# Two filler banks exchanged in the first retention chunks, and the load of w_b asked for later

**Trace summary.** The page is one execution under the profiler, slowest core; times in us unless marked ns, Lnnn a source line. Parts: engine busy times, 40 slices in busy tenths (PEclk is TensorE's granted clock), DMA queues, the critical chain, the costliest instruction groups (busy, mean ns, idle before and its releaser), DMA issues.

```text
span 871.4 us, 14972 instructions; the slowest of 8 cores (869.9 to 871.4 us)
## 1 busy us (share of the span) xinstructions
PE 809.0 (93%) x4784; PEld 404.8 (46%) x4872; DVE 452.5 (52%) x1082; ACT 391.0 (45%) x682; POOL 341.5 (39%) x364
## 2 busy tenths in 40 slices
PE   0079999999998999999999999999999999999996
PEld 0045445555554554545444444444444444444443
DVE  2457525787777867758533442344255412333436
ACT  3589746898567555546542122122212221222222
POOL 0136524665667846657310302211153143232333
PEclk9999999999999999999999999999999999999999
DMA  8988952230092000001210755326007170034143
GB/s 255 288 277 181 217 118 92 74 109 11 10 158 55 5 8 5 7 1 25 50 26 10 134 99 90 55 50 98 1 12 134 39 155 1 24 117 149 52 143 144
DMA packets 23425, 75.80 MB, mean 87 GB/s; under 512 B 2859, under 2 KB 9131, under 8 KB 21686
## 3 DMA queue, kind: packets, MB, share of 16 engines
q0 software_dynamic: 5328, 27.27, 19.6%
q1 hardware_dynamic: 18022, 47.59, 17.3%
HBM read 93.72 MB, written 8.39 MB: 117 GB/s over the span
## 4 chain that ended last, share of the span: by engine, by line
PE 87%; DMA 6%; issue 2%; ACT 1%; DVE 1%; POOL 1%; SPq 1%; DVEq 0%; POOLq 0%; ACTq 0%
PE P L350 65%; PE P L719 6%; PE P L742 6%; DMA wt<-ada_w 4%; DMA cm<-rope 2%; PE P L383 2%; PE P L436 2%; PE P L405 2%; PE P L498 1%; PE P L609 1%; PE P L522 1%; PE P L600 1%; PE P L601 1%; PE P L586 0%; PE P L419 0%
## 5 line engine op out<-in xcount | busy, mean ns | idle before, releaser
L350 PE MATMUL P<-xmt,vb 128*128 128x512 bf16 x1252 | 281.1, 379 | 1.5
L350 PEld LDWEIGHTS P<-xmt,vb 128*128 128x128 bf16 x1280 | 124.7, 98 | 149.4
L350 PE MATMUL P<-wt,xmt 128*128 128x512 bf16 x665 | 155.3, 382 | 5.0 <-ACT xmt L799 3.8
L350 PE MATMUL P<-xmt,wt 128*128 128x512 bf16 x490 | 116.0, 379 | 4.5 <-DVE tm L1125 3.4
L1559 POOL TENSOR_TENSOR kz<-tm,wt 128x1024 bf16<-128x1024 f32 x16 | 45.7, 2857 | 160.1 <-DVE wt L1367 160.1
L350 PEld LDWEIGHTS P<-wt,xmt 128*128 128x128 bf16 x688 | 65.7, 98 | 76.6 <-issue 6.2
L350 PEld LDWEIGHTS P<-xmt,wt 128*128 128x128 bf16 x512 | 49.0, 98 | 58.6 <-issue 3.6
L1330 DVE TENSOR_TENSOR wt<-P,wt 128x512 f32<-128x512 f32 x32 | 22.1, 692 | 83.5 <-ACT wt L979 83.5
L979 ACT ACTIVATE wt<-P 128x512 f32<-128x512 f32 x32 | 19.1, 597 | 94.7 <-PE P L350 94.7
L350 PE MATMUL P<-vb,wt 128*128 128x512 bf16 x256 | 59.8, 379 | 0.0
L719 PE MATMUL P<-kz,vb 128*128 128x512 bf16 x250 | 59.5, 379 | 0.3
(11 more groups left out here) (186 smaller groups left out, 1198.2 us busy)
## 6 DMA issues: line engine op xcount, KB each, us to landing
kz<-x SPq DMA_DIRECT2D x24, 512.0 KB, 8.3
wt<-x SPq DMA_DIRECT2D x24, 512.0 KB, 5.2
vb<-w_conv POOLq DMA_DIRECT2D x16, 512.0 KB, 10.1
out<-wt SPq DMA_DIRECT2D x15, 512.0 KB, 3.0
st<-ada_w SPq DMA_DIRECT2D x2, 2048.0 KB, 13.7
wt<-ada_w SPq DMA_DIRECT2D x2, 2048.0 KB, 28.5
vb<-w_mix POOLq DMA_DIRECT2D x8, 512.0 KB, 11.6
cm<-rope SPq DMA_DIRECT2D x33, 64.0 KB, 4.5
```

The lines of the kernel that those rows point to most:

```text
L350: ins = e.matmul(pf(b)[:, 0:wid], lhsT=lhs_(k), rhs=rhs_(k), start=(k == 0), stop=(k == 7))
```

**Old kernel.**

| | us |
|---|---|
| median of 3 runs | 874.11 (874.02 to 874.13) |
| the profiled execution's own time | 873.43 |
| its span, slowest of 8 cores | 871.4 (others from 869.9) |
| TensorE matmul busy | 809.0 (93%) |
| VectorE busy | 452.5 (52%) |
| ScalarE busy | 391.0 (45%) |
| GpSimd busy | 341.5 (39%) |

**Computes.**

```
xm = rmsnorm(x) * (1 + scale) + shift
h, bg, cg, za, q, k, v, zb, ga, gb = split(xm @ w_in)
q, k = rope2d(q), rope2d(k)
ret  = bidir_retention(q, k, v, ...)          # 16 chunks of 128 tokens per core
  # per chunk: scores = (q k^T) * mask;  out = scores v + (decayed q) state
y_a  = (silu(za) * bg * dwconv(cg * h)) @ w_a
y_b  = (silu(zb) * groupnorm(ret)) @ w_b
out  = rmsnorm(x + gate * ((sigmoid(ga) * y_a + sigmoid(gb) * y_b) @ w_out))
```

**Change tried.** In chunks 1 to 3 the two fillers exchange banks: the first takes the first bank of the previous chunk's outputs, the second takes bank 5. The load of w_b, which GpSimd issued right behind that of w_gb ahead of chunk 0, is issued in chunk 2 behind the normalization factors that GpSimd makes there.

```diff
@@ fillers()
         if n < 4:
             qbank[n + 2] = 5 if n else 7
-            banks = (5, RET_PAIR[n - 1][0]) if n else (6, 5, 6)
+            banks = (RET_PAIR[n - 1][0], 5) if n else (6, 5, 6)
             e = [g + (banks[i],) for i, g in enumerate(early[n]) if g]
             fill[n] = [[], e[0:1], e[1:], [], []] if n else [e[0:1], e[1:2], [], [], e[2:]]
@@ pool(e)
             weights("wgb", wgb, wgb_d)
-            e.wait_ge(S["v_mm"], 32)
-            weights("wb", wb, wb_d)
             bstate(0)
             query(1)
@@ pool(e), for n in range(NCH)
+                if n == 2:
+                    e.wait_ge(S["v_mm"], 32)
+                    weights("wb", wb, wb_d)
                 if n >= 12:
```

**Outcome.** The kernel needs nearly the same time, 0.14% more.

With both changes the kernel takes 875.31 us (median of 20 runs) against 874.06 us before (20 runs): ratio 1.0014, 95% interval 1.0007 to 1.002. It is slower by 1.2 us; 873.0 us was forecast. The profiled execution took 875.22 us with a span of 873.3 us.

What follows compares the result with a forecast made beforehand. The prediction took TensorE to set the kernel's end. Gains of 0.25 us in chunk 1 and 0.95 us in chunk 2, 1.2 us, less about 0.1 us for the next query, gave 873.0 us, range 872.2 to 874.1.

Steps and rivals of the forecast that it cites:

- the chain to the factors that chunk 4 waits for: Chunk 4's normalization starts when GpSimd's factors arrive, at 279.88 us; TensorE waits 0.41 us; hangs on chunk 3's start.
- the sentence on the other side: Next query waits 0.3 us in three chunks; w_b's load and issue delay factors or rope table 0.8 us: 874.6 us.

**Why the prediction was wrong.**

**What was forecast.** The first filler of chunks 1 to 3 would start 0.25, 0.95 and 0.3 us earlier; the third gain would be lost, because chunk 4 waits for a normalization that hangs on the start of chunk 3; moving w_b would help by keeping the rope table on time; the next query would lose about 0.1 us; so the kernel would gain about 1.1 us. It lost 1.2 us.

**The main cause of the loss.** The issue of the w_b load was put on GpSimd right ahead of its 64x1024 state product, which has no slack to VectorE. It takes 0.64 us of GpSimd, with 0.30 us ahead of it, and so pushes the product over VectorE's addition of the query (the last step of its rotation). The addition took 1.24 us instead of 0.43 us, and the normalization that chunk 4 waits for started 11.65 us behind the scores of chunk 3 instead of 10.69 us. With the load moved alone that distance was 11.24 us and the loop's first five chunks took 48.27 us instead of 47.71 us; with the bank exchange alone, on a core whose rope table came in time, it was 10.80 us and 47.39 us; with both 48.20 us; with the same bytes in two issues 12.17 us and 48.76 us. On every core that kept its clock chunk 5 begins 11.5 us behind that normalization, so every delay of it goes into the loop undiminished.

**The step that failed.** The prediction took the chain to the factors that chunk 4 waits for as fixed to the start of chunk 3 and put the moved load into its sum without any cost; it named the issue on GpSimd only in the sentence on the other side, at 0.8 us together with a late rope table. That sentence had the mechanism, though not the collision on VectorE: the delay is 0.96 us. The issue time could be read before: in the kernel before, GpSimd's issues of w_gb and of w_b stand in the timeline with 0.62 and 0.54 us, and the product ended 0.18 us ahead of the addition (271.04 + 1.89 = 272.93 against 273.11 us), so an issue put ahead of it had to collide. What a collision costs stood in the same trace, in chunk 0 of core 7 before, where the addition meets the product and takes 1.08 us instead of 0.43 us:

```profile
246.06 1.89 POOL L1528 TENSOR_TENSOR tm<-tm,cm 64x1024 f32<-64x1024 f32 x1
...
247.15 1.08 DVE L1229 TENSOR_TENSOR tm<-tm 128x512 bf16<-128x512 bf16 x1
```

**The second part of the loss is TensorE's clock.** TensorE's waits in chunk 4 grew from 0.88 us in two (0.47 + 0.41) to 1.66 us in three (0.46 + 0.79 + 0.41). The two for the outputs, core 7 after:

```profile
281.51 0.22 PE L600 MATMUL P<-vb,ex 128*128 128x128 bf16 x1 [0.46 <-ACT tm L943]
...
282.90 0.22 PE L600 MATMUL P<-vb,ex 128*128 128x128 bf16 x1 [0.79 <-ACT tm L943]
```

On some cores the granted clock then fell to half, the lower of its two levels, 1.2 GHz, about when the last of these waits ended and the long run of fillers began (0.50 on core 6 from 284 to 286 us). Core 4 and then core 7 with both changes, from 284 to 288 us (us, busy us of the engines, granted clock, DMA share, GB/s):

```profile
284.00:288.00 4.00, 3.90 (x17) 1.74 (x18) 3.72 (x14) 1.36 (x2) 3.35 (x4) 0.57 0.50 86
...
284.00:288.00 4.00, 4.00 (x25) 2.04 (x25) 3.72 (x15) 1.19 (x2) 3.35 (x4) 1.00 0.61 133
```

Such a core loses 1.7 us (1.4 and 1.5 us with the load in two halves), and the metric is that of the slowest core. With both changes at least one core had the 0.995 of such a fall in 16 of 17 runs, 25 of 136 core records in all, with a mean span of 873.01 us against 871.54 us for the others. With waits of 0.88 us (the kernel before), 0.98 us (exchange alone) and 1.20 us (load moved alone, or issued behind the product) no core had it, in 200, 80 and 144 records; with 1.80 us (old banks, load in two halves) 10 of 32 had it, with 2.18 us (both changes, two halves) 16 of 72. The mean clock of a whole run is a rough sign: with both changes and two halves a core whose clock was 0.53 from 284 to 286 us has a mean of 0.997. The chunks in the traces say it directly: chunk 4 is longer by 1.4 us or more on none of 32 cores with waits of up to 1.20 us, and on 6 of 20 with 1.66 us or more. So the falls go with the waits and not with the banks. The exchange has its share in them only by making the wait longer: the load moved alone has 1.20 us, and the 0.46 us on top come with the exchange, by which chunk 4 starts sooner. Why one core falls and its neighbour with the same waits does not is open. TensorE: Matmul & The Clock Gate of the Trainium skill says, in Part 1 on the clock gate, that the clock depends on how busy the engine has been recently; these runs agree.

Together: the loop adds 0.5 us on seven of the eight cores (on core 0, which had the late rope table before, it is 0.1 us shorter), and the fall of the clock adds up to 1.7 us on, in most runs, one or two of the eight (four in one run); in at least 12 of the 17 runs such a core was the slowest. That covers the measured 1.2 us. How it splits is only hinted at: the load moved alone has as long a loop (48.27 us) and no fall, and its ratio was 1.0005 (0.9995 to 1.0015) against the 1.0014 of both changes, so some 0.4 us would be the loop's and the rest the clock's, but that interval is as wide as the difference.

**The gains.** The earlier start of the fillers is real but was oversized. On ordinary cores chunks 1, 2 and 3 became 0.18, 0.28 and 0.10 us shorter (core 7), not 0.25, 0.95 and 0.3 us. The 0.95 us came from a single core: core 0, where a late rope table stretched chunk 2 to 9.02 us (it fell by 0.89 us); the other seven had 8.41 or 8.42 us and nothing of that to win. The query of the next chunk, which now waits for bank 5, was put at about 0.1 us in all. In chunk 2 it starts 260.99 - 260.08 = 0.91 us behind the scores instead of 261.10 - 260.31 = 0.79 us, and in chunk 3 269.12 - 268.21 = 0.91 us instead of 0.79 us: 0.12 us in each, together about twice what was allowed for. With the exchange alone the five chunks became 0.32 us shorter on a core whose rope table came in time (47.39 against 47.71 us), not 1.1 us.

**What was right.** Chunk 3's gain is lost in chunk 4: that chunk is bound by the normalization. Moving w_b did keep the rope table on time: with the exchange alone it came late on five of eight cores and made chunk 3 longer by up to 0.9 us, and with both changes on none.

**What to carry to other kernels.**

Moving a load also moves its issue: on an engine that computes, 0.6 us of issue must go where that engine and all that its next instructions touch have slack, and a product that ended 0.2 us ahead of another engine's operation has none. Before sizing a gain, look at the same stretch on all cores; the slowest core of a profile may show a wait that the other seven do not have. Waits of TensorE close behind one another cost more than their length once the clock falls behind them, and with eight cores it is enough that one falls.

**What the runs showed of the hardware.**

- VectorE's 128x512 bf16 addition of two SBUF operands, 0.42 us when clear of GpSimd, ended 0.27 to 0.30 us behind the end of GpSimd's 64x1024 product wherever it started at least 0.2 us ahead of that end, in every kernel (durations 1.24, 0.95 and 1.76 us in chunk 3 of three of them). Where it started 0.11 us ahead of the end it took its 0.42 us. SBUF — State Buffer of the Trainium skill, in "SBUF: two separate sides", says that VectorE and GpSimd hold a shared port pair as an exclusive lock for a whole instruction, also for a VectorE operation with two SBUF inputs beside a GpSimd one that reads SBUF; the traces agree.
- A 128x8 tensor_scalar on VectorE (one tensor input, f32) grew from 0.17 to 0.53 us beside GpSimd's 128x512 product and ended 0.04 us behind it.
- A DMA issue on GpSimd took 0.64 us for the whole of w_b (2 MB) and 1.17 us for two halves of it; the loads of w_v (0.5 MB each) took 0.62 us. It goes by the issue, not by the bytes.
- Neighbouring cores with the same waits differ in whether the clock falls. A fall costs 1.7 us with both changes (chunk 4: 16.52 against 14.84 us) and 1.4 to 1.5 us with the load in two halves (16.80 and 16.87 against 15.36 us).
